# Value products tied to the next scores: four heads a piece in A, a whole token side in B

### What is the reference?

```python
for l in range(DEPTH):
    h = rms_norm(x, g_mix[l])
    parts = jnp.split(h @ w_in[l], IN_SPLITS, axis=-1)
    # A: 8 query heads, 2 key heads, window of 128, width 64, sinks
    o_a = banded_attention(qa, ka, va, A_WINDOW - 1, a_sink[l])
    # B: 8 heads, scores over 64 + 32 columns, values of 64, causal
    o_b = mla_causal_attention(qn, qp, kn, kp, vb)
    # C: three dilated groups of 8 heads, joined by their denominators
    o_c = jnp.einsum('gbsh,gbshd->bshd', wts, jnp.stack(outs, axis=0))
    # M: 4 heads of width 128 over 256 memory tokens
    o_m = memory_attention(mq, mk, mv)
    y = jnp.einsum('bsnc,ncd->bsnd', jnp.stack([o_a, o_b, o_c, o_m], axis=2), w_branch[l])
    x = x + jnp.einsum('bsnd,de->bse', gates * y, w_out[l])
    u = rms_norm(x, g_mlp[l]) @ w_up[l]
    x = x + jnp.square(jax.nn.relu(u)) @ w_down[l]
```

### Which lines change?

- A takes four heads in one `scores` item (two banks, two heads' columns in each) and one `pv` item.
- B keeps pairs for its scores and makes one `pv` item of a whole token side, eight heads.
- `glue` ties a `pv` item to a later `scores` item: `arrange` places both, with nothing in between. A ties each `pv` to the next scores, C to the scores two pairs later.
- The turned probabilities get own places: A four in `q_c[:, 0]`, B eight (six of them where A's `q_a`, `k_a` and `v_a` were), M and C two each. A's items are planned earlier in the program's text, and the eviction into `q_c[:, 0]` waits for A's last `pv`.

```diff
-P_RING, PT_RING = {"C": 4, "": 4}, 2
+P_RING, PT_RING = {"C": 4, "": 4}, {"A": 4, "M": 2, "B": 8, "C": 2}
...
+    def glue(self, after):
+
+        self.tail, after.led = after, True
+        self.needs += [n for n in after.needs if n[0] is not self and n not in self.needs]
...
-                if it.opens:
-                    banks = open_banks(it.opens)
+                opens = it.opens + (it.tail.opens if it.tail else 0)
+                if opens:
+                    banks = open_banks(opens)
...
+        for it in (it, it.tail) if it.tail else (it,):
...
+            it.end = end = end + it.cost
+            free[it.engine] = it.end
+            placed[it.engine].append(it)
...
-        sc.opens = len(sts)
+        sc.opens = side
...
+        behind = {"A": 1, "C": 2}.get(branch)
+        if behind and len(unglued[branch]) == behind:
+            unglued[branch].pop(0).glue(sc)
...
+        ready_steps.extend(sts)
+        ready_copies.extend(copies)
+        if branch == "B" and not sts[-1]["ends"]:
+            return
+        sts, copies = list(ready_steps), list(ready_copies)
+        del ready_steps[:], ready_copies[:]
...
-            together = [(h, A_H // A_KV + (h ^ 1)) for h in range(A_H // A_KV)]
+            together = [(h, A_H // A_KV + (h ^ 1), h + 1, A_H // A_KV + h) for h in range(0, A_H // A_KV, 2)]
...
+        pt_free["A"] = moved["qC0"]
+        spread(heads_of(l, "A", A_H), a_from, m_from + 10)
+        moved["qC0"] = steps[-1]["pv"]
...
-        spread(heads_of(l, "A", A_H), a_from, m_from + 10)
+        pt_free["M"] = pt_free["C"]
         spread(heads_of(l, "M", M_H), m_from + 10, b_from)
+        pt_free["B"] = steps[-1]["pv"]
         spread(heads_of(l, "B", B_H), b_from, gates_from - 4.0)
+        pt_free["C"] = steps[-1]["pv"]
...
+        turned_probs = {"A": [q_c[:, 0, i] for i in range(PT_RING["A"])], "M": [probT[:, i] for i in range(PT_RING["M"])],
+                        "C": [probT_c[:, i] for i in range(PT_RING["C"])]}
+        turned_probs["B"] = [early[:, i * S:(i + 1) * S] for i in range(lent)] + turned_probs["M"]
...
-                        for st, b in zip(a["sts"], it.banks):
-                            h = st["h"]
+                        for n_in, st in enumerate(a["sts"]):
+                            h, b, c = st["h"], it.banks[n_in % side], n_in // side * full + at_col
...
-                    for k, v in enumerate(vs):
-                        for st in sts:
+                    side = 1 if branch == "M" else 2
+                    for n_in, k, v in [(n_in, k, v) for n_in in range(0, len(sts), side) for k, v in enumerate(vs)]:
+                        for st in sts[n_in:n_in + side]:
```

More of the change, by code:

```diff
@@ L67, in __init__ @@
         self.banks, self.uses = [], []
-        self.end = None
+        self.end, self.tail, self.led = None, None, False
+    def glue(self, after):
+        self.tail, after.led = after, True
+        self.needs += [n for n in after.needs if n[0] is not self and n not in self.needs]
 LOOK = {"PE": 0.1, "ACT": 0.25, "DVE": 0.25, "POOL": 0.0, "DMA": 0.0}
@@ L84, in arrange @@
             followers.setdefault(before, []).append(it)
-        if not it.needs:
+        if not it.needs and not it.led:
             waiting[it.engine].append((it.since, it))
@@ L114, in arrange @@
         waiting[it.engine].remove((ready, it))
[L115 to L131, removed]
+        end = begin
+        for it in (it, it.tail) if it.tail else (it,):
+            if it.opens:
+                for k, (_, b) in enumerate(sorted(open_banks(it.opens), key=lambda r: r[1])):
+                    it.banks.append(b)
+                    it.uses.append(bank_use[b])
+                    bank_use[b] += 1
+                    bank_closer[b] = it.closed_by[k]
+            it.end = end = end + it.cost
+            free[it.engine] = it.end
+            placed[it.engine].append(it)
+            left -= 1
+            for after in followers.get(it, ()):
+                missing[after] -= 1
+                if not missing[after] and not after.led:
+                    at = max(b.end + (lag if lag is not None else 0.0 if b.engine == after.engine else hop)
+                             for b, lag in after.needs)
+                    at = max(at, after.since)
+                    waiting[after.engine].append((at, after))
     return placed
@@ L361, in head_steps @@
         sts, masks_of = [], []
-        vs = {"A": ("vA",), "M": ("vM",), "B": ("vB%d" % (hs[0] // 4),)}.get(branch, ("vC0", "vC1", "vC2"))
+        vs = {"A": ("vA",), "M": ("vM",), "B": ("vB0", "vB1")}.get(branch, ("vC0", "vC1", "vC2"))
         for h in hs:
@@ L369, in head_steps @@
                       l=l, before=mine[-P_RING[ring]] if len(mine) >= P_RING[ring] else None,
-                      pt_slot=len(mine) % PT_RING if branch == "C" else s % PT_RING,
-                      pt_before=(mine if branch == "C" else steps)[-PT_RING] if len(mine if branch == "C" else steps) >= PT_RING else None)
+                      pt_slot=len(turned_steps[branch]) % PT_RING[branch], pt_free=pt_free[branch])
+            own = turned_steps[branch]
+            if len(own) >= PT_RING[branch]:
+                st["pt_free"] = own[-PT_RING[branch]]
+            own.append(st)
             i = groups.get((l, branch, tt))
@@ L383, in head_steps @@
             branch, tuple(n_ + "C%d" % g for g in range(C_G) for n_ in "qk"))
-        cost = 4 * sts[0]["blocks"] * P / 2400 * (2 if branch == "B" else 1) + (0.25 if branch in "AC" else 0.15)
-        sc = item("scores", "PE", cost, [o for d in ds for o, _ in plain_turns[d]], sts=sts,
+        each, side = sts[0]["blocks"], 2 if branch in "ABC" else 1
+        cost = 0.108 * len(sts) * each + 0.35 if branch in "AC" else 0.216 * len(sts) * each + 0.05
+        sc = item("scores", "PE", cost, [o for d in ds for o, _ in plain_turns[d]], sts=sts, side=side,
                   turns=[t for d in ds for _, t in plain_turns[d]])
-        sc.opens = len(sts)
+        sc.opens = side
         for d in ds:
             plain_last.setdefault(d, []).append(sc)
+        behind = {"A": 1, "C": 2}.get(branch)
+        if behind and len(unglued[branch]) == behind:
+            unglued[branch].pop(0).glue(sc)
         for n_in, st in enumerate(sts):
@@ L393, in head_steps @@
                       [sc] + (before["turns"] if before else []) + (held["heads"] if branch == "C" else []),
-                      st=st, of=sc, at=n_in, e=count("tile"), pv=held["heads"][0] if branch == "C" else None)
-            sc.closed_by.append(mk)
+                      st=st, of=sc, at=n_in % side, col=n_in // side * each * P, e=count("tile"),
+                      pv=held["heads"][0] if branch == "C" else None)
+            sc.closed_by = (sc.closed_by + [mk])[-side:]
             masks_of.append(mk)
@@ L402, in head_steps @@
             st["turns"] = []
-            free_at = st["pt_before"]["pv"] if st["pt_before"] else None
+            free_at = st["pt_free"]["pv"] if isinstance(st["pt_free"], dict) else st["pt_free"]
             pt = item("pturn", "PE", 0.06 + 0.108 * blocks, [nm], st=st, m=blocks)
             pt.opens = 1
-            pc = item("pcopy", "ACT", act_cost(blocks * P), [pt, free_at], chain="pcopy", of=pt, st=st, m=blocks, pv=free_at)
+            pc = item("pcopy", "ACT", act_cost(blocks * P), [pt, (free_at, 3.0) if free_at is not None and free_at.kind == "vmove" else free_at],
+                      chain="pcopy", of=pt, st=st, m=blocks, free=free_at)
             pt.closed_by = [pc]
@@ L409, in head_steps @@
             copies.append(pc)
+        ready_steps.extend(sts)
[4 more added lines that the diff above has]
+        del ready_steps[:], ready_copies[:]
         first, i = sts[0], sts[0]["i"]
-        pv = item("pv", "PE", 0.22 * first["blocks"] + 0.2, copies + [(values_at[v], 3.0 if values_at[v].kind == "vmove" else None)
-                                                                     for v in vs], sts=sts,
+        cost = 0.109 * len(sts) * first["blocks"] + 0.25 if branch != "M" else 0.218 * first["blocks"]
+        pv = item("pv", "PE", cost, copies + [(values_at[v], 3.0 if values_at[v].kind == "vmove" else None) for v in vs], sts=sts,
                   first=first["first"], k=count("pv"), values=[values_at[v] for v in vs], group=group_at[i])
+        unglued[branch].append(pv)
         for st in sts:
@@ L435, in split_outs @@
             stat_last[name, c0 + c] = (lo, lo, [])
+    turned_steps, pt_free, unglued = {b: [] for b in HEADS}, {b: None for b in HEADS}, {b: [] for b in HEADS}
+    ready_steps, ready_copies = [], []
     split_at = {}
@@ L516, in plan @@
         m_from = axis[0]
+        for b in HEADS:
+            turned_steps[b], unglued[b] = [], []
+        pt_free["A"] = moved["qC0"]
+        spread(heads_of(l, "A", A_H), a_from, m_from + 10)
+        moved["qC0"] = steps[-1]["pv"]
         for i in range(2):
@@ L704, in hybrid_block @@
         rot = sb("rot", [P, D])
```

(53 more changed lines are left out.)

### Where does the old version spend its time?

One profiled execution on the slowest core, in us unless ns is written; L12 is line 12 of the kernel. 1 busy time (PEld: TensorE's weight loads), 2 busy tenths in 40 slices (PEclk: granted clock), 3 DMA queues, 4 the chain that ended last, 5 costly groups with the idle time before them and its releaser, 6 DMA issues.

```text
span 1208.7 us, 17209 instructions
## 1 busy us (share of the span) xinstructions
PE 1196.8 (99%) x6184; PEld 980.9 (81%) x6184; DVE 819.7 (68%) x1319; ACT 694.6 (57%) x1063; POOL 142.6 (12%) x128
## 2 busy tenths in 40 slices
PE   8999999999999999999999999999999999999998
PEld 7878787778778888888888878877777888888887
DVE  5877889896766764544567688898776766544444
ACT  5666776665554465455466677666555544655453
POOL 5511323210000000000011123223000000000000
PEclk8999999999999999999999999999999999999999
DMA  9555544464557566666656454444554555656662
GB/s 253 172 166 150 167 142 122 140 198 139 161 169 223 177 176 188 190 179 188 195 163 197 139 161 140 140 140 141 188 152 148 176 190 176 187 179 191 187 180 103
DMA packets 112497, 204.67 MB, mean 169 GB/s; under 512 B 10272, under 2 KB 18976, under 8 KB 112416
## 3 DMA queue, kind: packets, MB, share of 16 engines
q1 hardware_dynamic: 106128, 194.64, 52.9%
q10 hardware_dynamic: 5744, 8.92, 2.5%
q0 software_dynamic: 544, 0.03, 0.1%
HBM read 200.41 MB, written 1.05 MB: 167 GB/s over the span
## 4 chain that ended last, share of the span: by engine, by line
PE 98%; DMA 1%; ACT 0%; issue 0%; ACTq 0%; DVE 0%
PE ps_d L1385 24%; PE ps_d L1386 23%; PE ps_d L1387 23%; PE ps_b L1385 5%; PE ps_b L1386 5%; PE ps_b L1387 5%; PE ps_b L1414 4%; PE ps_b L1438 4%; PE ps_b L1473 3%; PE ps_b L1446 2%; DMA xs<-in_x_dram 1%; PE ps_d L1357 0%; ACT w_hi L944 0%; ACT k_c L1022 0%; ACT q_c L997 0%
## 5 line engine op out<-in xcount | busy, mean ns | idle before, releaser
L1125 DVE TENSOR_TENSOR w_lo<-raw,w_hi 128x1024 fp32r<-128x1024 f32 (+4 forms) x381 | 451.4, 1189 | 283.1 <-ACT w_hi L944 281.9
L944 ACT ACTIVATE w_hi<-raw 128x1024 fp32r<-128x1024 f32 (+4 forms) x381 | 390.9, 1027 | 398.1 <-PE ps_d L1387 293.7
L1385 PE MATMUL ps_d<-w_hi,h_hi 128*128 128x512 f32 (+3 forms) x704 | 282.7, 402 | 0.5 <-ACT q_c L997 0.5
L1387 PE MATMUL ps_d<-w_hi,h_lo 128*128 128x512 f32 (+3 forms) x704 | 267.4, 380 | 0.0
L1386 PE MATMUL ps_d<-w_lo,h_hi 128*128 128x512 f32 (+3 forms) x704 | 267.3, 380 | 0.0
L1385 PE MATMUL ps_d<-w_hi,r_hi 128*128 128x512 f32 (+1 forms) x552 | 219.1, 397 | 0.0
L1387 PE MATMUL ps_d<-w_hi,r_lo 128*128 128x512 f32 (+1 forms) x552 | 214.0, 388 | 0.0
L1386 PE MATMUL ps_d<-w_lo,r_hi 128*128 128x512 f32 (+1 forms) x552 | 214.0, 388 | 0.0
L1385 PEld LDWEIGHTS ps_d<-w_hi,h_hi 128*128 128x128 f32 x704 | 132.6, 188 | 29.3 <-issue 5.8
L1387 PEld LDWEIGHTS ps_d<-w_hi,h_lo 128*128 128x128 f32 x704 | 132.4, 188 | 25.1
L1386 PEld LDWEIGHTS ps_d<-w_lo,h_hi 128*128 128x128 f32 x704 | 132.9, 189 | 19.6
(11 more groups left out here) (158 smaller groups left out, 1202.3 us busy)
## 6 DMA issues: line engine op xcount, KB each, us to landing
raw<-in_w_in_dram SPq DMA_DIRECT2D x151, 512.0 KB, 3.6
raw<-in_w_up_dram SPq DMA_DIRECT2D x64, 512.0 KB, 3.7
raw<-in_w_down_dram SPq DMA_DIRECT2D x64, 512.0 KB, 3.9
raw<-in_w_branch_dram SPq DMA_DIRECT2D x32, 512.0 KB, 3.8
raw<-in_m_w_kv_dram SPq DMA_DIRECT2D x16, 512.0 KB, 4.9
raw<-in_w_out_dram SPq DMA_DIRECT2D x16, 512.0 KB, 3.7
early<-in_b_gate_dram ACTq DMA_DIRECT2D x16, 256.0 KB, 3.9
raw<-in_w_in_dram SPq DMA_DIRECT2D x8, 384.0 KB, 3.4
```

Of the source, the lines that this page charges most:

```text
L944: nc.scalar.activation(w_hi[:, u % RING, 0:kn, 0:cn], raw[:, u % RAW, 0:kn, 0:cn], ACT.Copy).then_inc(hi_split, 1)
L1125: nc.vector.tensor_tensor(w_lo[:, u % RING, 0:kn, 0:cn], raw[:, u % RAW, 0:kn, 0:cn], w_hi[:, u % RING, 0:kn, 0:cn].bitcast(F32), ALU.subt ...
L1385: nc.tensor.matmul(o, hi[:, a["c"], cut], wh, start=a["first"], stop=False)
L1387: last = nc.tensor.matmul(o, lo[:, a["c"], cut], wh, start=False, stop=a["last"])
```

### What were the times without the change?

| | |
|---|---|
| median of three runs | 1209.11 us (1209.1 to 1210.12) |
| the profiled execution's own time | 1211.05 us |
| its span | 1208.7 us |
| granted TensorE clock, share of full | 0.997 |
| TensorE (PE) busy | 1196.8 us, 99% |
| VectorE (DVE) busy | 819.7 us, 68% |
| ScalarE (ACT) busy | 694.6 us, 57% |

### What was predicted before the run?

The prediction took TensorE's own stream as the bound. Savings of 11.2 us from fewer pieces and 2.7 us from joints, less 3 us of new waits, made about 11 us: 1198.3 us, range 1193 to 1205.

### Faster or slower?

Faster: a run takes 0.87% less time than it did.

The changed kernel takes 1199.07 us (median of four runs, 1197.31 to 1200.15), the kernel before 1209.15 us. The ratio is 0.9913, 95% interval 0.9896 to 0.993: about 10.1 us less.

A forecast was written before the change was run, and what follows sets the result against it.

The forecast's parts named there:

- TensorE sets the end, so only its own stream counts: Whole kernel: TensorE is 98% of the chain of waits; a change pays only by taking time out of its stream.
- 28 pieces less at 0.40 us, 11.2 us: A's score and value pieces, B's value pieces, two layers: 28 fewer, each costing about 0.40 us whatever it holds; 11.2 us saved.
- 18 joints at 0.15 us, 2.7 us: Value pieces tied to next scores, 6 in A and 12 in C: 0.15 us gained at each, 2.7 us.
- 3 us of new waits, from A's serial rounds and B's eight heads: A's four-head chain runs one round at a time, B's value piece waits for eight turned heads: 3 us lost.
- A's serial rounds push M, B and C late, 1214 us: Rival: A's rounds on busy VectorE delay M, B and C; TensorE waits some 16 us, giving 1214 us; chance of slower 0.07.

### Why was the prediction right, and where its terms were off?

The main cause: a float32 piece that uses half of the array's rows (scores of A and C) or half of its columns (values of A, B and C) costs TensorE 0.36 to 0.41 us beside its streaming, each time it stands between weight products, and the change has 28 such pieces less and 14 more of them directly behind one another (joints). Two heads' values took 0.79 us over two blocks of 128 keys and 1.22 us over four: 0.107 us for one head and block, and 0.36 us for the piece itself. With all merging and tying undone and everything else of the change kept, the kernel took 1211.80 us, so pieces and joints are worth 12.7 us together. The count gives 8 score pieces at 0.41 and 20 value pieces at 0.36, 10.5 us, and 14 joints at 0.19, 2.7 us: 13.2 us.

The Trainium skill says in "TensorEngine Tiling (Array Packing)", under Tiling Modes, that a change of tiling mode, unlike a change of tile, drains TensorE. The trace agrees as far as a price goes: 0.36 to 0.41 us for a piece that changes the mode, nothing for one that does not. With M's values, which fill the array, in 4 pieces in place of 16 the kernel took 1200.31 us in place of 1199.07; four heads took 1.80 us in one piece and four times 0.44 us apart.

The prediction gave 1198.3 us and 1193 to 1205; 1199.07 was measured. Point by point:

- *TensorE sets the end, so only its own stream counts.* Right: 98% of the chain before and after, and TensorE's busy time fell by 12.5 us while VectorE's and ScalarE's stayed.
- *28 pieces less at 0.40 us, 11.2 us.* The mechanism was right. The price mixed a score piece with a value piece; apart they are 0.41 and 0.36 us, so 10.5 us.
- *18 joints at 0.15 us, 2.7 us.* Two misses that cancel, by luck. A joint is worth 0.19 us: with C's ties alone taken away, 12 joints less, the kernel took 2.3 us more. But the order before already had 4 joints by chance, so 14 are new: 2.7 us. What the term left out is larger: with all ties taken away the kernel took 1208.38 us, most of the gain gone. Counted from A's first score piece to the end, so without the kernel's start, which varies by itself, that is 8.1 us more than the changed kernel. Joints explain 3.0 us of it. With C's ties priced by their own run, what remains lies with A's: the order without them makes waits of 4.3 us, 3.1 of them for divided probabilities in A. The last 0.8 us no row places.
- *3 us of new waits, from A's serial rounds and B's eight heads.* The size was near, 2.0 us on record, but the places were wrong. A's serial rounds make no wait; it was the untied A that waited. TensorE does not wait at B's value piece for its eight heads either; it waits later, because the piece ends late: VectorE idles 1.31 us before it can copy B's result, the low weight part stands behind that copy, and TensorE waits 1.0 us a layer for it. With that copy planned 1.5 us later those waits went and the kernel took 1197.07 us; with B's values by pairs of heads they went too, but another of 0.6 us a layer came, and with the twelve more pieces the kernel took 1201.15 us. Not priced at all were the lent places with the new order: with the merging undone they left the kernel 2.4 us slower than before (ratio 1.0018, 1.0009 to 1.0027), of which 2.0 us are recorded waits at weight products. Places and order were not tried apart.
- *A's serial rounds push M, B and C late, 1214 us.* That did not come: the waits of the changed kernel that were not there before add up to 2.0 us in the record.

So 13.2 us less from pieces and joints, and 2.4 us more from the rest, come to 10.8 us; 10.1 us were measured in the medians, and 10.3 us in the profiled executions from A's first score piece to the end.

### What carries over to other kernels?

Where TensorE streams full-array products, count how often it leaves them for products on half of its rows or columns: each visit has a fixed price, here about 0.4 us, whatever it holds, so put more into a visit or put two visits side by side. Pieces that keep the array whole need not be merged. A larger piece ends later, so look at what waits for its end on the other engines, and keep work that TensorE needs soon ahead of that wait in their lists.

### What did the runs show of the hardware?

Going from a piece on half the columns straight to one on half the rows is not free, but cheaper than going back to whole-array products between them: 2.30 us for both pieces joined against 2.49 us apart. Counted as changes between whole array, half columns and half rows, two pieces apart have four and joined ones three. Beside their streaming they cost 0.77 us (0.36 and 0.41) apart and 0.58 us joined, both some 0.19 us a change; this is an estimate from these rows. Part of it shows on the way in: C's value piece starts 0.32 us behind the weight product ahead of it (264.57 to 264.89 us with C's ties away), M's 0.23 us (162.61 to 162.84), which is the normal step.

And a change between float32 and split weight products costs nothing as long as the array stays whole: M's single-head pieces that stand alone, scores or values, take 0.44 to 0.46 us, and four heads' values in one piece 1.80 us.
